# Two places for modulation quarters, an early first unit for the back projection, and a VectorE copy of one turned piece, in a two-layer hybrid diffusion trunk

**Profiler page.** The page is one execution under the profiler, slowest core; times in us unless marked ns, Lnnn a source line. Parts: engine busy times, 40 slices in busy tenths (PEclk is TensorE's granted clock), DMA queues, the critical chain, the costliest instruction groups (busy, mean ns, idle before and its releaser), DMA issues.

```text
span 3716.1 us, 60301 instructions
## 1 busy us (share of the span) xinstructions
PE 3447.0 (93%) x23140; PEld 2927.0 (79%) x23140; DVE 1586.6 (43%) x2371; ACT 1465.9 (39%) x2452; POOL 532.6 (14%) x709
## 2 busy tenths in 40 slices
PE   6998888899899999999999989988998999999997
PEld 5877776677788888999999767876777788888886
DVE  4223223778534532543543332325886344224323
ACT  4222123688533432532532322225886343223221
POOL 0142021333111100100100132021332110000000
PEclk8999987899999999999999999978999999999999
DMA  6235453111113323433433424452111232223223
GB/s 220 53 126 155 143 141 107 33 35 32 47 64 140 113 92 100 160 126 122 157 123 115 124 86 142 140 147 65 29 33 45 100 116 98 89 99 140 96 90 107
DMA packets 277629, 385.68 MB, mean 104 GB/s; under 512 B 56800, under 2 KB 216992, under 8 KB 276064
## 3 DMA queue, kind: packets, MB, share of 16 engines
q1 hardware_dynamic: 259664, 321.45, 27.6%
q0 software_dynamic: 17808, 62.08, 4.5%
HBM read 326.90 MB, written 56.56 MB: 103 GB/s over the span
## 4 chain that ended last, share of the span: by engine, by line
PE 74%; DMA 6%; issue 5%; DVE 4%; ACT 4%; PEld 4%; ACTq 1%; DVEq 1%; SPq 0%; PEldq 0%; POOL 0%
PE psum L1079 19%; PE psum L1080 18%; PE psum L1081 18%; PE psum L1395 4%; PE psum L1365 4%; DMA region<-in_ada_w 3%; ACT region L1815 2%; DMA region<-in_ffn_out 2%; PE psum L1092 1%; PEld psum L1079 1%; PEld psum L1081 1%; PEld psum L1080 1%; PE psum L1382 1%; DVE part L2069 1%; PE psum L1326 1%
## 5 line engine op out<-in xcount | busy, mean ns | idle before, releaser
L1079 PE MATMUL psum<-part,part 128*128 128x512 f32 (+2 forms) x4304 | 1536.5, 357 | 50.4 <-DVE part L2069 42.2
L1080 PE MATMUL psum<-part,part 128*128 128x512 f32 (+2 forms) x4304 | 1510.3, 351 | 0.0
L1081 PE MATMUL psum<-part,part 128*128 128x512 f32 (+2 forms) x4304 | 1509.8, 351 | 0.0
L2069 DVE TENSOR_TENSOR part<-region,part 128x1024 fp32r<-128x1024 f32 (+4 forms) x460 | 551.4, 1199 | 1188.0 <-ACT part L1877 527.9
L1079 PEld LDWEIGHTS psum<-part,part 128*128 128x128 f32 x4304 | 817.2, 190 | 161.3 <-issue 68.9
L1080 PEld LDWEIGHTS psum<-part,part 128*128 128x128 f32 x4304 | 817.9, 190 | 83.1 <-issue 4.8
L1081 PEld LDWEIGHTS psum<-part,part 128*128 128x128 f32 x4304 | 817.3, 190 | 78.0
L1877 ACT CAST part<-region 128x1024 fp32r<-128x1024 f32 x220 | 231.1, 1050 | 463.3 <-PE psum L1081 451.0
L1815 ACT ACTIVATE region<-psum,region 128x1280 f32<-128x1280 f32 (+1 forms) x216 | 268.2, 1242 | 40.5 <-DVE region L2384 27.2
L1868 ACT CAST part<-region 128x1408 fp32r<-128x1408 f32 x80 | 109.8, 1373 | 371.2 <-DMA region<-in_ffn_out 259.5
L1824 ACT COPY region<-psum 128x512 f32<-128x512 f32 (+1 forms) x400 | 191.8, 516 | 105.8 <-PE psum L1382 95.9
(11 more groups left out here) (202 smaller groups left out, 2901.9 us busy)
## 6 DMA issues: line engine op xcount, KB each, us to landing
region<-in_ffn_in SPq DMA_DIRECT2D x220, 512.0 KB, 3.5
region<-in_ffn_out SPq DMA_DIRECT2D x80, 704.0 KB, 4.0
region<-in_ada_w SPq DMA_DIRECT2D x80, 512.0 KB, 4.4
proj<-region SPq DMA_DIRECT2D x96, 128.0 KB, 4.0
region<-xdram POOLq DMA_DIRECT2D x20, 512.0 KB, 6.8
region<-in_ada_w SPq DMA_DIRECT2D x4, 2048.0 KB, 23.4
region<-in_w_out SPq DMA_DIRECT2D x16, 512.0 KB, 3.5
xdram<-region POOLq DMA_DIRECT2D x32, 256.0 KB, 2.5
```

The lines of the kernel that those rows point to most:

```text
L1079: mm(out, a[0], b[0], start=start, stop=False)
L1080: mm(out, a[0], b[1], start=False, stop=False)
L1081: return mm(out, a[1], b[0], start=False, stop=stop)
L2069: return v.tensor_tensor(lo, x, hi.bitcast(F32), ALU.subtract)
```

**Old kernel.**

| what | value |
|---|---|
| time, median of 3 runs | 3725.53 us (3722.64 to 3727.02) |
| profiled execution: its time, its span | 3717.92 us, 3716.1 us |
| busy TensorE (PE), VectorE (DVE), ScalarE (ACT), GpSimd (POOL) | 3447.0, 1586.6, 1465.9, 532.6 us |
| granted TensorE clock, mean | 0.961 |
| 300 to 500 us (project, layer 0): PE busy; DMA share; GB/s | 166.95 of 200 us; 0.49; 146 |
| 680 to 965 us (attend, layer 0): PE; DVE; ACT busy | 263.61; 226.07; 224.73 of 285 us |

**Reference program.**

```python
s_lat, s_ctx = silu(c), silu(c_ctx)
for l in range(2):
    mod_l = split((s_lat @ ada_w[l] + ada_b[l]), 6)       # ada_w: 1024 x 6144
    mod_c = split(s_ctx @ ada_w[l] + ada_b[l], 6)
    hl, hc = modulate(rms_norm(x), ...), modulate(rms_norm(ctx), ...)
    p = concat(hc, hl) @ w_in[l]                          # one joint projection
    # differential attention: two softmax maps per head, joined
    s = einsum('bqhmd,bkhmd->bhmqk', q, k); w = softmax(s)[map 0] - lam * softmax(s)[map 1]
    # latent attention: one softmax map per head; both: out = w @ v
    # gated linear attention and retention: chunked scans in both directions
    x = x + mod[2] * rms_norm(concat(heads) @ w_out[l])
    gate, up = split(h @ ffn_w_in[l]); x = x + mod[5] * rms_norm((silu(gate) * up) @ ffn_w_out[l])
```

**Change tried.** There are three parts. (1) Modulation quarters alternate between two places, each with its semaphore; two are loaded at the start of project, and the load of quarter j+2 waits for the product of quarter j. (2) The first back unit of a block goes to a place of its own, which nothing in hidden uses, and its load no longer waits for the last gate product; the cut of that unit reads the new place. The second load still waits for the gate, and both are issued ahead of the loop. (3) In the loops over 1,280 keys, VectorE instead of ScalarE copies the two-tile piece (p == 2) of each joined map's turned probabilities; the semaphore of kept pieces is split into one for each engine.

```diff
+        BACK_FIRST = W_AT + 5 * UNIT
...
+        P_QUARTERS = [P_ADA, take(KD, P)]
...
+            def by_dve(self, q, p):
+
+                return self.nk == NT and q % 2 == 1 and p == 2
+
+            def kept(self, i, at):
+
+                if at < 0:
+                    i, at = i - 1, at + self.per * OUTS
+                whose = [self.by_dve(k // self.per, k % self.per) for k in range(self.per * OUTS)]
+                own, tiles = sum(x == whose[at] for x in whose[:at + 1]), self.base - self.short + i
+                if whose[at]:
+                    return sem("pt_kept_v"), sum(whose) * tiles + own
+                return sem("pt_kept_a"), (CT * OUTS if self.base else 0) + (len(whose) - sum(whose)) * tiles + own
...
             def load_ada(l, j):
-                if j:
-                    sp.wait_ge(sem("side_made"), SIDE_BASE[l] + side_index(l, "ada", j - 1) + 1)
+                if j >= 2:
+                    sp.wait_ge(sem("side_made"), SIDE_BASE[l] + side_index(l, "ada", j - 2) + 1)
...
-                sp.dma_start(P_ADA, src[:, :, j % ADA_M * P:(j % ADA_M + 1) * P]).then_inc(sem("quarter_in"), 16)
+                sp.dma_start(P_QUARTERS[j % 2], src[:, :, j % ADA_M * P:(j % ADA_M + 1) * P]).then_inc(sem(f"quarter_in{j % 2}"), 16)
...
-                load_ada(l, 0)
+                for j in range(2):
+                    load_ada(l, j)
...
+                sp.wait_ge(sem("wb_ready"), units + 1 + single)
+                sp.dma_start(region(BACK_FIRST, kk * P), t["ffn_out"][l, 0, :, 0:kk * P]).then_inc(sem("wb_in0"), 16)
                 sp.wait_ge(sem("gate_made"), (block[0] + 1) * KH + 1)
-                with sp.Fori(0, KD) as u:
+                sp.wait_ge(sem("wb_ready"), units + 2)
+                sp.dma_start(region(raw[1], kk * P), t["ffn_out"][l, 0, :, kk * P:2 * kk * P]).then_inc(sem("wb_in1"), 16)
+                with sp.Fori(1, KD) as u:
...
                     def values(m, i, h, after):
-                        pe.wait_ge(sem("pt_kept"), a.step(i, 2 * h + 1, a.per - 1) + 1)
+                        last = a.per * (2 * h + 2) - 1
+                        pe.wait_ge(*a.kept(i, last))
+                        if a.nk == NT:
+                            pe.wait_ge(*a.kept(i, last - 1))
...
                     def slot(m, i, joins, turns, products, backs):
                         for at in turns:
-                            if a.has(at):
+                            if a.has(at) and not a.by_dve(at[1], at[2]):
                                 keep_turned(*at)
...
-            def unit_hi(l, block, c, j):
+            def unit_hi(l, block, c, j, raw_at=None):
...
-                nc.scalar.copy(region_r(hi[j], kk * P), region(raw[j], kk * P)).then_inc(sem("wb_hi"), 1)
+                nc.scalar.copy(region_r(hi[j], kk * P), region(raw_at or raw[j], kk * P)).then_inc(sem("wb_hi"), 1)
...
-                unit_hi(l, block, 0, 0)
+                unit_hi(l, block, 0, 0, BACK_FIRST)
...
+                    def keep_turned(i, q, p):
+                        dve.wait_ge(sem("turned"), a.step(i, q, p) + 1)
+                        h = q // 2
+                        if begun(i) or h > 1 or a.base:
+                            dve.wait_ge(sem("pv_made"), a.heads(i, h) - 1)
+                        first, end = a.pieces[p]
+                        v.tensor_copy(A_PT[h % 2][1][:, first:end, :].rearrange("p a b -> p (a b)"),
+                                      bank(a.bank(q, p), (end - first) * P)).then_inc(sem("pt_kept_v"), 1)
+
                     def slot(m, i, joins, turns, products, backs):
                         if backs:
                             keep_values(m, i, *backs)
                         if i is not None:
                             greatest(m, i)
+                        for at in turns:
+                            if a.has(at) and a.by_dve(at[1], at[2]):
+                                keep_turned(*at)
                         if joins:
                             join_maps(*joins)
```

**Estimate beforehand.** The prediction took TensorE, busy for 93% of the span, to set the time. Its terms, 41 + 11 + 16 = 68 us off 3725.5, gave about 3657 us, with a range of 3641 to 3680.

**After the run.** Run time went down by 2.3%.

| kernel | median | range | ratio to before (95% interval) |
|---|---|---|---|
| before | 3726.28 us | 3722.64 to 3732.49 | |
| after | 3639.57 us | 3638.04 to 3639.86 | 0.9765 (0.9748 to 0.9782) |

The kernel is 86.7 us faster by the medians. I had forecast 3657 us, 68 us off, with 3641 as the low end: the direction was right, and the gain was larger than the range allowed, by 1.4 us at its edge. The profiled execution of before had a span of 3716.1 us, that of after 3636.2, so the two traces show 79.9 us between them.

What follows compares the result with a forecast made beforehand.

Steps and rivals of the forecast that it cites:

- the quarters: Modulation quarters in project: a second place starts loads one side product earlier, taking 41 us off 44.8 us of TensorE waits.
- the starts of the back projection: Five starts of project_back: an early load and a cut after the last gate shorten TensorE's waits, 11 us off.
- the discount: Waits taken at less than their length: 41 us off for 44.8 us of waits for modulation quarters.
- VectorE's copy of the two-tile piece: Attend: the copy leaves ScalarE, so the exponential starts about 0.3 us earlier; 0.25 us for 64 heads, 16 us off.
- The feared case: VectorE's copy delays the maximum some 0.4 us in 64 heads, quarters land no earlier: about 3740 us; chance of slower 0.03.

**Why the gain was larger than the 68 us of the prediction.**

**The main cause of the outcome.** Most of the gain is the wait of TensorE for modulation quarters. With one place, a load could start only when the product before had read the place, and needed 4.4 us to land, while the one unit of main product in between took about 3 us. With two places alone the kernel took 3673.5 us against 3726.5, 50.7 us off by the ratio (44 to 57), out of 87 for the whole change. The wait fell from 44.8 us in 29 cases to 2.2 us in one.

**The step that failed: sizing a wait by its length, and by less than that.** The prediction took 41 us for the quarters, from 44.8 us of waits, and 11 us for the starts of the back projection, from five waits of 2.0 to 3.4 us. Alone they measured 50.7 and 16.4 us. A small part is the discount: 42.6 us of waits for quarters went in the trace, and the five waits were 12.8 us together. What was put at nothing is the clock. Where TensorE stood for 1.5 us on average before a quarter, again and again, the granted clock fell to half for a few microseconds now and then: two drops in the first project stage of the profiled execution before, three and four in two other kernels with the same stage, none with the change. In slices of 10 us such a drop shows as 0.83 (or as two slices that lose as much together), so it takes 1.7 us of clock. As an estimate, two to four drops of at most 1.7 us on top of 42.6 to 45.1 us of waits (by three traces, less the 2.2 us that stayed) make 46 to 52 us, and 50.7 was measured.

That the idle time costs the clock is shown by a kernel with the loads left as late as they were and throw-away products in most of these waits. It had no drop in that stage and ran 6.7 us faster (ratio 0.9982, 0.9972 to 0.9991) with more work. The busy time of the stage's 256-wide products, summed, was 404.9, 406.0 and 409.0 us with two, three and four drops, and 400.5 both with the waits filled and with the waits gone. The stage itself took 466.0 us with the filler, against 464.3, 468.4 and 469.6 with two, three and four drops, as the filler was longer than the waits. The Trainium skill, TensorE: Matmul & The Clock Gate, in its section on HAM oscillation, tells of a kernel that waits for a transfer between short runs of products and pays for a slower clock at each of them; the traces here agree in kind and not in number, with two to four drops for 22 to 24 waits in layer 0.

**The starts of the back projection.** The mechanism held: an early load and a cut right after the last gate remove all five waits; those of TensorE for a cut weight fell from 42.2 to 30.9 us. The size missed for the same reason. A drop of the clock followed 10 of the 20 starts in four traces that have these waits and none of the 10 in the two that do not. At 1.7 us or less for each drop, and one to four of them in an execution, the waits and the clock make 14 to 20 us as an estimate, and 16.4 was measured. The interval of that part alone, 11 to 21 us, also holds the 12.8 us of waits by themselves, so here the clock stands on the traces and not on the time.

**VectorE's copy of the two-tile piece.** The prediction took 16 us: the exponential would start 0.3 us earlier, 0.25 us would come back for each head, and the copy would fit a gap of VectorE. Alone it measured 12.7 us (8 to 17), and attend was 14.7 us shorter in its trace. The wait before the values' products went from 30.4 to 13.0 us in 60 cases; the copy took 0.42 us and fitted. This term was right in mechanism and a little high.

**The other side.** The feared case was VectorE's copy delaying the next maximum and the quarters landing no earlier. The first half came about only in small: ScalarE's waits for the maximum rose from 27.2 us in 70 cases to 39.3 in 112 (40.5 in 114 with that copy alone), but attend still became shorter. The second did not: the DMA share in project of layer 0 rose only from 0.39 to 0.42, the quarters took 4.5 us to land instead of 4.4, and TensorE waited for none of them in that layer.

**What stays open.** The two traces show 79.9 us between them, the medians 86.7. The profiled execution of the kernel before, 3717.9 us, was faster than each of its timed ones (3721.7 to 3733.5). The clock bears on that. The mean clock was 0.961 in that execution; of 17 timed runs of the same kernel, the four with a mean clock of 0.957 took 3728.5 to 3733.5 us, the three with 0.960 took 3721.7 to 3725.0, and the ten between took 3722.1 to 3730.0. Which drops made the difference is not known, as they were not counted in the timed runs. The three parts alone sum to 79.8 us by their ratios, 7.8 less than the 87.6 of all; the intervals are wide enough to hold that, and the forecast had no term for the parts helping each other.

**What to carry to other kernels.**

When TensorE waits for one buffer again and again, count the waits, but look at the granted clock behind them too: a second place can give back the waits and the products that ran slowly after them. The rows of one execution show one draw of these drops, and the waits by themselves were a low estimate here, 42.6 us for a measured 50.7. A copy can move to another engine cheaply if it lies in that engine's gap, and its worth is what the next constraint leaves: 0.23 us of the 0.3 here.

**What was unexpected of the hardware.**

The granted clock fell to its lower level of 1.2 GHz now and then in a stretch where TensorE waited often but briefly: 1.5 us on average and 2.1 at most in project of layer 0 before. How often it fell differed between executions of the same stage (two, three and four times in three traces). The four runs of the kernel before that were timed with the kernel after spread over 9.9 us, the four of the kernel after over 1.8 us; that the drops make the whole of that spread is not shown. More work made the kernel faster: 31 times six throw-away products in the waits took 6.7 us off.
